# Five instruction orders and the PSUM bank choice of a two-layer mixed kernel drawn anew

**Profile.** How to read it: one execution, slowest core, us unless ns; L and a number is a source line. 1 busy time by engine, 2 the same in 40 slices (tenths; PEclk the granted TensorE clock), 3 DMA queues, 4 the chain that set the end, 5 groups by cost and what they waited for, 6 DMA issues and landing times.

```text
span 729.0 us, 20842 instructions; the slowest of 8 cores (719.5 to 729.0 us)
## 1 busy us (share of the span) xinstructions
PE 653.7 (90%) x8308; PEld 485.0 (67%) x8393; DVE 532.9 (73%) x1260; ACT 475.1 (65%) x929; POOL 338.2 (46%) x398
## 2 busy tenths in 40 slices
...
GB/s 157 189 169 107 94 41 80 125 135 160 138 108 2 144 150 73 80 60 31 197 157 193 222 184 132 66 115 178 126 137 132 158 82 76 123 145 126 107 33 73
DMA packets 37847, 87.57 MB, mean 120 GB/s; under 512 B 7279, under 2 KB 12655, under 8 KB 36086
## 3 DMA queue, kind: packets, MB, share of 16 engines
...
q0 software_dynamic: 4912, 18.23, 16.0%
...
...
## 4 chain that ended last, share of the span: by engine, by line
PE 54%; DMA 12%; DVE 11%; POOL 8%; ACT 7%; issue 6%; SPq 1%; POOLq 0%; DVEq 0%; ACTq 0%
PE psb L643 17%; PE psb L638 10%; PE psb L668 6%; PE psb L1004 5%; DMA t_xb<-xp 3%; DVE t_EA L1389 3%; DMA t_EA<-xp 2%; PE psb L1069 2%; DMA t_EA<-hd 2%; POOL t_thp L1741 2%; DMA t_catA<-cd 2%; PE psb L868 1%; DMA hd<-t_hx 1%; DMA t_EA<-bnd 1%; ACT t_EA L1140 1%
## 5 line engine op out<-in xcount | busy, mean ns | idle before, releaser
L1389 DVE SCALAR_TENSOR_TENSOR t_EA<-psb,t_par,t_EA 128x256 f32<-128x256 f32 x288 | 118.4, 474 | 12.0 <-ACT t_EA L1140 11.3
L668 PE MATMUL psb<-t_EA,t_Wab 128*128 128x259 bf16 x768 | 100.8, 281 | 1.8 <-DVE t_EE L1526 1.0
L1741 POOL TENSOR_TENSOR t_thp<-t_thp,t_EA 128x512 f32<-128x512 f32 (+1 forms) x54 | 63.9, 1184 | 49.4 <-ACT t_thp L1147 48.7
L668 PEld LDWEIGHTS psb<-t_EA,t_Wab 128*128 128x128 bf16 x768 | 73.5, 100 | 17.1 <-DVE t_EE L1526 1.4
L643 PE MATMUL psb<-t_Wab,t_EA 128*128 128x512 bf16 (+3 forms) x392 | 81.2, 349 | 4.0 <-DVE t_qnb L1405 0.9
L1762 POOL TENSOR_SCALAR t_rst<-t_st 128x1 f32<-128x1 f32 (+1 forms) x17 | 3.8, 221 | 146.5 <-ACT t_EA L1308 79.9
L638 PE MATMUL psb<-t_EA,t_Wab 128*128 128x128 bf16 (+1 forms) x1088 | 65.5, 218 | 0.8 <-DVE t_EA L1459 0.6
L638 PE MATMUL psb<-t_xb,t_Wab 128*128 128x128 bf16 (+1 forms) x1088 | 64.0, 217 | 1.7 <-DVE t_DT L1651 1.7
L638 PEld LDWEIGHTS psb<-t_xb,t_Wab 128*128 128x128 bf16 x1088 | 60.4, 98 | 5.2 <-issue 2.7
L638 PEld LDWEIGHTS psb<-t_EA,t_Wab 128*128 128x128 bf16 x1088 | 61.8, 98 | 2.8 <-DVE t_EA L1459 0.8
L643 PE MATMUL psb<-t_Wab,t_xb 128*128 128x512 bf16 (+1 forms) x252 | 60.1, 379 | 3.7 <-DVE t_DT L1651 1.8
...
## 6 DMA issues: line engine op xcount, KB each, us to landing
...
```

Source lines behind the costliest of these rows:

```text
L668: i = on.at(e.matmul(bank[b][:, 0:259], lhsT=WC(c)[:, j, k, :], rhs=XT[u % 2][:, k, :], start=(k == 0), stop=(k == 7)))
L1389: on.at(e.scalar_tensor_tensor(out=yv[k % 4], in0=bank[bk][:, r:r + 256], scalar=w, in1=yv[k % 4], op0=ALU.mult, op1=ALU.add)).then_inc(dv ...
L1741: on.at(e.tensor_tensor(out=pair_of(thp[:], W), in0=pair_of(thp[:], W), in1=pair_of(yv2(k), W), op=ALU.mult)).then_inc(pool_silu)
```

**Timings so far.**

| | before |
|---|---|
| median of 3 runs | 732.66 us (729.12 to 732.87) |
| profiled execution: span of the slowest core | 729.0 us (cores 719.5 to 729.0) |
| TensorE matmul busy | 653.7 us (90%), 8308 instructions |
| VectorE busy | 532.9 us (73%) |
| ScalarE busy | 475.1 us (65%) |
| GpSimd busy | 338.2 us (46%) |
| chain that ended last | TensorE 54%, DMA 12%, VectorE 11%, GpSimd 8%, ScalarE 7%, issue 6% |
| DMA | 87.57 MB, mean 120 GB/s |

**Task.**

```python
def ab_layer(h, norm_g, w_in, ...):
    z = rms_norm(h, norm_g) @ w_in                 # a_q a_k a_v a_g b_qkv b_g b_beta b_alpha
    o_a = swa_prompt(q, k, v, sinks) * silu(a_g)   # samples: swa_sample, from the cache
    c, new_hist = causal_conv(b_qkv, conv_hist, conv_w)
    o_b, s_new = gated_delta_rule(bq, bk, bv, beta, g, s0, chunk)
    o_b = rms_norm(o_b, o_norm) * silu(b_g)
    return h + concatenate([o_a, o_b]) @ w_out
def pool_layer(h, norm_g, w_in, w_grp, scale, w_out, hist, pos0):
    u, gate = split(rms_norm(h, norm_g) @ w_in)
    mixed = einsum(windowed_means(u) - u, w_grp) * scale
    return h + (mixed * silu(gate)) @ w_out
```

**Patch.** All five tables are written anew: the same steps, each once, in another order, and in TensorE's table with other banks (2,563 words before and after). No function is touched. The core of the diff, the first and last lines of the tables:

```diff
@@ -47,170 +47,168 @@
 ORDER_PE = """
-NB.0:0 PQ.0:1 NB.1:2 NB.2:3 PC.0.0.0:4 PC.1.0.0:5 MX:6 PC.1.0.1:7 PC.1.0.2:0 PC.1.0.3:2 PK.0:4 PK.1:3 PQ.1:5 PQ.2:7 PC.0.1.0:0
-PC.1.1.0:2 PK.2:1 PC.1.1.1:0 AT.0:4 MY:5 PC.1.1.2:3 AS.0.0.0:6 DT.0.0:5 AS.0.0.1:4 AS.0.0.2:2 AS.0.0.3:0 AS.0.0.4:5 PC.1.1.3:6
-PC.0.2.0:4 AS.0.1.0:2 AS.0.1.1:0 AS.0.1.2:3 NB.3:6 DY2.0:4 PC.1.2.0:7 AV.0.0:1 AT.1:5 PC.1.2.1:2 AS.0.1.3:1 AS.0.1.4:0 DG.0.0:3 G.0.0:1
-DV.0:3 DK.0.0:04 PC.1.2.2:1 PC.1.2.3:0 L1.0:4 AT.2:3 AV.0.1:7 G.0.1:2 G.1.0:1 NB.4:0 PQ.3:6 PC.2.0.0:5 PC.2.0.1:0 AS.1.0.0:2 AS.1.1.0:1
...
-EU.16.1:2 EO.14.0:1 EO.14.1:3 EP.15.0:7 EP.15.1:5 EG.16.0:4 EM.15.0:6 EM.15.1:0 EP.16.0:2 EP.16.1:7 EG.16.1:5 EM.16.0:2 EO.15.0:6
-EO.15.1:7 EM.16.1:0 EO.16.0:1 EO.16.1:3
+NB.0:7 NB.1:3 NB.2:6 PC.0.0.0:7 MX:2 PC.1.0.0:0 PC.1.0.1:5 PQ.0:2 PC.1.0.2:6 MY:0 PC.1.0.3:1 PK.0:5 PQ.1:7 PK.1:4 PC.0.1.0:1 PQ.2:6 AT.0:4
+PK.2:7 PC.1.1.0:2 PC.1.1.1:3 AS.0.0.0:5 PC.1.1.2:0 DT.0.0:4 AS.0.0.1:3 AS.0.0.2:5 AS.0.0.3:2 PC.1.1.3:4 AS.0.0.4:3 PC.0.2.0:5 AS.0.1.0:1
+PC.1.2.0:7 AS.0.1.1:0 AS.0.1.2:6 AV.0.0:5 DG.0.0:3 DY2.0:2 AS.0.1.3:1 AS.0.1.4:4 G.0.0:6 PC.1.2.1:0 AT.1:3 PC.1.2.2:1 DK.0.0:54 AV.0.1:2
+DV.0:5 PC.1.2.3:6 L1.0:3 NB.3:0 AS.1.0.0:4 G.0.1:5 G.1.0:2 LR.0.2:7 NB.4:3 AV.1.0:4 PQ.3:6 PC.2.0.0:1 PC.2.0.1:0 PK.3:7 AS.1.1.0:3 AT.2:5
...
+EP.15.0:2 EP.15.1:4 EG.16.0:7 EM.15.0:1 EO.14.0:6 EO.14.1:7 EP.16.0:4 EM.15.1:5 EG.16.1:0 EP.16.1:2 EM.16.0:6 EO.15.0:5 EO.15.1:7
+EM.16.1:1 EO.16.0:2 EO.16.1:4
 """
 ORDER_ACT = """
-NA.0 NB.0 PQ.0 NA.1 NA.2 NB.1 NB.2 PC.0.0.0 CA.0.0.0 CA.0.0.1 CA.0.0.2 CB.0.0.0 CA.0.0.3 CA.1.0.0 CA.1.0.1 CB.0.0.1 CA.1.0.2 CA.1.0.3
-CB.1.0.0 PK.0 PQ.1 PK.1 CB.1.0.1 NA.3 PC.0.1.0 PQ.2 PK.2 NB.3 CA.0.1.0 CA.0.1.1 CA.0.1.2 CA.0.1.3 CB.0.1.0 AT.0 CB.0.1.1 CA.1.1.0
...
-EP.16.0 EP.16.1 EG.16.0 EG.16.1
+NA.0 NB.0 NA.1 NA.2 NB.1 NB.2 PC.0.0.0 CA.0.0.0 CA.0.0.1 CA.0.0.2 CA.0.0.3 CB.0.0.0 CB.0.0.1 CA.1.0.0 CA.1.0.1 PQ.0 CA.1.0.2 CB.1.0.0
+CA.1.0.3 PK.0 PQ.1 PK.1 NA.3 PC.0.1.0 CB.1.0.1 NA.4 CA.0.1.0 CA.0.1.1 CA.0.1.2 CA.0.1.3 CB.0.1.0 PQ.2 AT.0 CB.0.1.1 CA.1.1.0 CA.1.1.1 MW
...
+EN.16 EU.15.0 EP.14.1 EU.15.1 EG.15.1 EU.16.0 EP.15.0 EU.16.1 EG.16.0 EP.15.1 EP.16.0 EG.16.1 EP.16.1 SB.8.1
 """
 ORDER_DVE = """
-NB.0 MX NB.1 NB.2 TP.0.0.0.0 TP.0.0.0.1 TP.0.0.0.2 TP.0.0.1.0 TP.0.0.1.1 TP.0.0.1.2 TP.1.0.0.0 TP.1.0.0.1 TP.1.0.0.2 TP.1.0.1.0
-TP.1.0.1.1 TP.1.0.1.2 PK.0 PK.1 PN.0 PN.1 PK.2 TP.0.1.0.0 TP.0.1.0.1 TP.0.1.0.2 MY MZ TP.0.1.1.0 TP.0.1.1.1 TP.0.1.1.2 TP.1.1.0.0
...
-EO.14.1 EG.16.0 EG.16.1 EM.16.0 EM.16.1 EO.15.0 EO.15.1 EO.16.0 EO.16.1
+MX NB.0 NB.1 NB.2 MY TP.0.0.0.0 TP.0.0.0.1 TP.0.0.0.2 TP.0.0.1.0 TP.0.0.1.1 TP.0.0.1.2 TP.1.0.0.0 TP.1.0.0.1 TP.1.0.0.2 PK.0 TP.1.0.1.0
+PK.1 TP.1.0.1.1 TP.1.0.1.2 PN.0 PN.1 MZ TP.0.1.0.0 TP.0.1.0.1 TP.0.1.0.2 TP.0.1.1.0 TP.0.1.1.1 TP.0.1.1.2 MW TP.1.1.0.0 TP.1.1.0.1
...
+EO.15.1 EO.16.0 EO.16.1
 """
 ORDER_POOL = """
-LD.5 NA.0 LD.12 LD.13 LD.2 LD.1 LD.7 LD.0 LD.6 LD.3 LD.8 LD.4 NA.1 NA.2 HO.0.0 CB.0.0.0 CB.0.0.1 CB.1.0.0 PK.0 PK.1 HO.0.1 NA.3 CB.1.0.1
-CB.0.1.0 LD.9 LD.10 CB.0.1.1 MZ PK.2 CB.1.1.0 HA.2 HO.0.2 CB.1.1.1 CB.0.2.0 DY3.0 CB.0.2.1 NA.4 DK.0.0 L1.0 LD.11 CB.1.2.0 CB.1.2.1 NA.5
-NA.6 PK.3 CB.2.0.0 KD.0.0 CB.2.0.1 PK.4 CB.2.1.0 SW CB.2.1.1 DY3.1 SK.0 SK.1 KD.1.0 DK.1.0 DK.1.1 SK.2 NA.7 L1.1 SK.3 CB.2.2.0 HA.3 HA.4
...
+LD.7 LD.1 NA.0 LD.0 LD.12 LD.2 LD.13 NA.1 LD.5 LD.6 LD.3 NA.2 LD.8 LD.4 HO.0.0 CB.0.0.0 CB.0.0.1 CB.1.0.0 PK.0 PK.1 NA.3 HO.0.1 CB.1.0.1
+MZ NA.4 CB.0.1.0 LD.9 CB.0.1.1 LD.11 PK.2 CB.1.1.0 LD.10 HO.0.2 CB.1.1.1 DY3.0 CB.0.2.0 CB.0.2.1 HA.2 DK.0.0 CB.1.2.0 CB.1.2.1 NA.5 L1.0
+KD.0.0 PK.3 CB.2.0.0 NA.6 CB.2.0.1 HA.3 PK.4 CB.2.1.0 SW CB.2.1.1 DY3.1 SK.0 CB.2.2.0 DK.1.0 SK.1 DK.1.1 KD.1.0 L1.1 SK.2 NA.7 SK.3 HA.4
...
 """
 ORDER_SP = """
-LI.0 LI.3 LI.7 LI.2 LI.6 LI.4 LI.5 LI.1 NA.1 NA.2 HO.0.2 NA.3 NA.4 MX PK.0 LI.8 SW CB.2.1.3 NA.5 CB.2.0.3 AC.0 SK.0 NA.6 SK.1 SK.3 SK.2
-AC.1 GI.0 CI.1 CB.2.2.3 AC.2 RI.2.1 RI.2.0 RI.2.2 NA.7 SO CB.3.0.3 NA.8 CB.3.1.3 CB.3.2.3 RI.3.1 CI.0 AC.3 RI.3.0 RI.3.2 CB.4.0.3
...
-SB.8.1 O.15.0 O.15.1 EO.11.1 O.16.0 O.16.1 EO.12.1 EO.13.1 EU.15.1 EU.16.1 EO.14.1 EO.15.1 EO.16.1
+LI.7 LI.3 LI.1 LI.4 LI.0 LI.6 LI.2 LI.5 NA.1 NA.2 NA.3 NA.4 AC.0 CB.2.0.3 LI.8 MX SW CB.2.1.3 GI.0 PK.0 SK.0 RI.2.1 CI.0 NA.6 NA.5 SK.1
+HO.0.2 CB.2.2.3 NA.8 AC.1 AC.2 NA.7 RI.2.0 GI.1 SK.2 RI.2.2 SO CB.3.1.3 CB.3.0.3 SK.3 RI.3.1 CB.3.2.3 AC.3 RI.3.0 GI.2 NA.10 CB.4.0.3
...
+EO.11.1 O.16.0 O.16.1 EO.12.1 EO.13.1 EU.15.1 EU.16.1 EO.15.1 EO.14.1 EO.16.1
 """
```

More of the change, by code:

```diff
@@ L54 @@
[L54 to L57, removed]
@@ new lines @@
+PC.2.0.2:2 PC.2.0.3:1 LX.0.2:54 PQ.4:0 LR.0.4:4 PC.2.1.0:5 LX.0.4:41 LR.0.8:4 AV.1.1:3 PC.2.1.1:2 DT.1.0:6 AS.2.0.0:1 LX.0.8:77 DW.0.0:3
+PK.4:4 AS.2.0.1:5 DT.1.1:1 AC.0:7 AV.2.0:2 PC.2.1.2:6 PC.2.1.3:7 G.2.0:5 PC.2.2.0:1 G.1.1:2 PC.2.2.1:0 SW:76 DY2.1:4 DG.1.0:3 G.2.1:4
+SK.0:7 NB.5:0 AS.2.1.0:1 AT.3:3 AS.2.1.1:6 DG.1.1:2 DV.1:6 DK.1.0:23 AS.3.0.0:7 DK.1.1:50 PC.2.2.2:1 PC.2.2.3:4 PQ.5:2 SK.1:7 AS.3.0.1:5
+AS.3.1.0:6 AT.4:3 AS.3.1.1:0 L1.1:5 NB.6:6 PK.5:4 AV.2.1:7 LR.1.2:1 AC.1:5 PQ.6:3 LX.1.2:67 SK.2:1 LR.1.4:5 AS.4.0.0:0 AV.3.0:1 LX.1.4:50
@@ new lines @@
+AS.4.0.1:7 SK.3:1 LR.1.8:6 PC.3.0.0:0 PC.3.0.1:6 LX.1.8:17 AC.2:5 PC.3.0.2:4 LR.1.16:2 PC.3.0.3:7 SO:1 LX.1.16:60 PC.3.1.0:2 LR.1.32:5
+PC.3.1.1:6 G.3.0:1 AV.3.1:4 LX.1.32:57 PC.3.1.2:0 PK.6:2 LC1.1:5 PC.3.1.3:7 LC2.1:5 DT.2.0:6 G.4.0:4 AV.4.0:0 DW.1.0:1 DW.1.1:5 PC.3.2.0:7
+DT.2.1:6 PC.3.2.1:1 SA.1.0:34 AS.4.1.0:0 G.3.1:6 AS.4.1.1:3 PC.3.2.2:4 SB.1.0:10 AV.4.1:5 AT.5:6 G.4.1:3 NB.7:7 AS.5.0.0:6 DY2.2:1 NB.8:5
+AS.5.0.1:2 PC.3.2.3:7 AC.3:0 DG.2.0:1 AS.5.1.0:5 AS.5.1.1:0 SA.1.1:21 AT.6:6 DG.2.1:5 DK.2.0:40 DK.2.1:27 PQ.7:5 SB.1.1:10 PC.4.0.0:4
@@ new lines @@
+L1.2:6 PC.4.0.1:2 AS.6.0.0:0 AS.6.0.1:6 AV.5.0:1 G.5.0:3 LR.2.2:6 PK.7:0 LX.2.2:17 LR.2.4:4 DV.2:1 AS.6.1.0:6 PC.4.0.2:2 AV.5.1:7
+PC.4.0.3:4 AS.6.1.1:5 PC.4.1.0:0 LX.2.4:36 PC.4.1.1:5 LR.2.8:1 AT.7:2 PC.4.1.2:3 AC.4:4 G.6.0:6 LX.2.8:47 PC.4.1.3:2 PC.4.2.0:4 LR.2.16:7
+PQ.8:0 AC.5:5 PK.8:1 OC.0.0:7 PC.4.2.1:2 LX.2.16:37 AV.6.0:5 LR.2.32:6 G.5.1:3 PC.4.2.2:7 NB.9:4 PC.4.2.3:6 LX.2.32:20 AS.7.0.0:5 G.6.1:1
+LC1.2:7 NB.10:2 AS.7.0.1:6 LC2.2:7 AV.6.1:0 DT.3.0:5 G.7.0:3 DW.2.0:2 DW.2.1:6 PC.5.0.0:0 PC.5.0.1:4 PC.5.0.2:1 SA.2.0:23 AS.7.1.0:7
@@ new lines @@
+PC.5.0.3:5 OC.1.0:0 DT.3.1:6 PQ.9:3 PC.5.1.0:4 AT.8:7 PK.9:2 SB.2.0:15 PC.5.1.1:0 AS.7.1.1:1 O.0.0:6 PC.5.1.2:5 G.8.0:4 AS.8.0.0:7 DY2.3:6
+PC.5.1.3:0 G.7.1:1 DG.3.0:2 AC.6:7 AV.7.0:3 DG.3.1:5 AS.8.0.1:6 DK.3.0:27 PQ.10:0 DK.3.1:35 AV.7.1:2 DV.3:3 AS.8.1.0:7 AS.8.1.1:6 L1.3:5
+SA.2.1:74 AV.8.0:2 PC.5.2.0:5 AT.9:7 LR.3.2:6 PC.5.2.1:3 LX.3.2:64 AS.9.0.0:2 LR.3.4:1 AS.9.0.1:6 SB.2.1:74 AS.9.1.0:2 LX.3.4:61 G.8.1:7
+NB.11:6 PC.5.2.2:4 AV.8.1:1 AS.9.1.1:5 LR.3.8:3 PC.5.2.3:6 NB.12:2 LX.3.8:57 PK.10:1 LR.3.16:2 G.9.0:3 LX.3.16:75 PC.6.0.0:2 AC.7:5 AC.8:4
@@ new lines @@
+LR.3.32:6 PC.6.0.1:5 PC.6.0.2:3 LX.3.32:64 PC.6.0.3:7 LC1.3:0 PQ.11:1 LC2.3:2 DT.4.0:0 DW.3.0:4 AV.9.0:5 DW.3.1:6 PC.6.1.0:2 PC.6.1.1:0
+PK.11:7 AT.10:4 AV.9.1:3 DT.4.1:6 G.10.0:5 G.9.1:2 PC.6.1.2:4 PC.6.1.3:6 AS.10.0.0:5 NB.13:0 G.10.1:1 AS.10.0.1:5 PC.6.2.0:7 NB.14:3
+PC.6.2.1:0 AS.10.1.0:2 PQ.12:4 DY2.4:3 PK.12:5 AV.10.0:6 AS.10.1.1:1 DG.4.0:2 PC.6.2.2:3 PC.6.2.3:7 DG.4.1:0 AC.9:1 G.11.0:2 AT.11:6
+AV.10.1:1 PQ.13:0 AS.11.0.0:3 PC.7.0.0:6 PC.7.0.1:7 AS.11.0.1:5 PK.13:4 AS.11.1.0:1 AT.12:5 AS.11.1.1:2 DK.4.0:31 DK.4.1:62 PC.7.0.2:7
@@ new lines @@
+AV.11.0:5 AS.12.0.0:3 AS.12.0.1:6 AC.10:1 PC.7.0.3:2 AS.12.1.0:3 AV.11.1:5 L1.4:1 O.0.1:6 LR.4.2:1 PQ.14:3 LX.4.2:75 AC.11:2 PC.7.1.0:0
+LR.4.4:1 AS.12.1.1:6 PC.7.1.1:4 PC.7.1.2:7 LX.4.4:51 PK.14:6 LR.4.8:2 PC.7.1.3:5 PC.7.2.0:4 LX.4.8:20 PC.7.2.1:1 DV.4:0 G.12.0:2 G.11.1:7
+AV.12.0:1 PC.7.2.2:5 PC.7.2.3:0 AT.13:1 G.12.1:4 NB.15:2 NB.16:5 AS.13.0.0:0 AS.13.0.1:1 AS.13.1.0:0 AV.12.1:1 PC.8.0.0:5 PC.8.0.1:2
+LR.4.16:0 AS.13.1.1:3 OC.1.1:7 O.1.0:1 LX.4.16:67 PC.8.0.2:0 LR.4.32:4 AT.14:7 PC.8.0.3:6 O.1.1:2 PQ.15:4 SA.3.0:73 PK.15:5 AV.13.0:2
@@ new lines @@
+AS.14.0.0:7 PQ.16:1 OC.2.0:2 AV.13.1:7 SB.3.0:06 PC.8.1.0:3 O.2.0:2 PC.8.1.1:6 PK.16:5 G.13.0:2 G.14.0:0 AC.12:2 AS.14.0.1:7 AS.14.1.0:4
+PC.8.1.2:2 PC.8.1.3:6 PC.8.2.0:7 PC.8.2.1:1 G.13.1:5 SA.3.1:43 AS.14.1.1:6 PC.8.2.2:0 LX.4.32:72 G.14.1:6 SB.3.1:35 PC.8.2.3:1 AT.15:2
+G.15.0:7 LC1.4:5 AS.15.0.0:4 AS.15.0.1:3 AV.14.0:5 OC.2.1:6 O.2.1:1 AC.13:0 AV.14.1:4 AS.15.1.0:2 G.16.0:3 AT.16:1 AS.15.1.1:5 O.3.0:6
+DT.5.0:7 AV.15.0:4 LC2.4:2 AS.16.0.0:5 DT.5.1:0 DW.4.0:1 AS.16.0.1:6 DW.4.1:4 AV.15.1:5 G.15.1:2 OC.3.0:7 AS.16.1.0:1 AC.14:6 O.3.1:4
@@ new lines @@
+SA.4.0:05 O.4.0:6 G.16.1:7 DY2.5:4 SB.4.0:50 AS.16.1.1:1 DG.5.0:4 DG.5.1:3 O.4.1:0 DK.5.0:42 DK.5.1:63 O.5.0:5 SA.4.1:43 E2.0:2 L1.5:6
+O.5.1:5 SB.4.1:20 AV.16.0:1 EU.0.0:4 LR.5.2:7 EG.0.0:1 OC.3.1:7 E2.1:0 LX.5.2:63 EU.0.1:4 LR.5.4:0 EU.1.0:3 EG.0.1:1 LX.5.4:36 EP.0.0:2
+LR.5.8:7 DV.5:5 EP.0.1:3 EP.1.0:6 LX.5.8:02 O.6.0:4 LR.5.16:0 EM.0.0:7 E2.2:5 EM.0.1:2 EU.1.1:1 LX.5.16:70 O.6.1:6 LR.5.32:3 EO.0.0:0
+LX.5.32:46 EU.2.0:3 AV.16.1:0 LC1.5:1 EO.0.1:7 LC2.5:2 DT.6.0:4 EP.1.1:1 OC.4.0:2 DW.5.0:5 DW.5.1:6 EG.1.0:3 DT.6.1:5 O.7.0:7 EG.1.1:2
```

(40 more changed lines are left out.)

198 lines of the change are left out of this document (65 added, 133 removed).

**Outcome.** Change in run time: +1.6%.

| | before | after |
|---|---|---|
| median time | 732.76 us | 746.67 us |
| ratio to before | | 1.0161, 95% interval 1.0118 to 1.0205 |
| profiled execution: span of the slowest core | 729.0 us | 738.8 us (the execution took 740.36) |
| all cores of the profiled execution | 719.5 to 729.0 us | 722.4 to 738.8 us |
| TensorE matmul busy, slowest core | 653.7 us | 663.7 us |

The forecast was 727.5 us; the kernel became slower. The median of after is over four executions, one of which (819.38 us) ran with four cores at a lower clock throughout; the ratio is formed of the three others, 740.36, 743.61 and 749.73 us. Further down the changed kernel is measured once more, in a later session, with a smaller loss: 734.69 us, ratio 1.0056.

What follows compares the result with a forecast made beforehand. TensorE was taken to limit the middle, and prompt tile 1's load the start. Terms: 5 us off for PC.0.0.0, 2 on for q projection, 3 off for waits, 1 on for middle and end: 727.7; predicted 727.5 us, between 718 and 737.

Steps and rivals of the forecast that it cites:

- The start: First 30 us, TensorE busy 4.21 us, held by prompt tile 1's load: PC.0.0.0 starts 3 to 7 us earlier, 5 counted.
- prompt tile 1, issued last: SyncE's load, eighth of eight, lands at 30.0 us; TensorE idles 11.09 us until 33.33; new order issues it third.
- hang on tile 2: TensorE's new order needs tile 2's transposes before PC.0.0.0; the load, now seventh of eight, lands at 25 to 28 us.
- The q projection of the sample tile: At the start, 3.62 us before, no longer hidden in TensorE's idle time: costs about 2 us at a higher clock.
- The later weights: Weights kv, c1 and q come later, which can give part of the gain back as waits at 30 to 50 us.
- 3 off from fewer waits between 30 and 200 us: TensorE idles 25.6 us between 30 and 200 us; fewer waits there save 3 us.
- 1 on for the middle and the end: TensorE is the limit mid-kernel, busy 96.98 us from 200 to 300; the newly drawn order loses 1 us.
- The strongest way to the other side: Weights land late, first projections wait, new bank waits take 1% of the middle: 740 us; slower by over 0.5%: 0.17.

**Why the prediction was wrong.**

**The main cause.** The kernel was first measured at 746.67 us against 732.76, ratio 1.0161, because SyncE's new order issues one load too late for the TensorE that now arrives earlier. It is the last of the three loads that bring the convolved q, k and v of unit 2 (tiles 3 and 4) back: 256 KB of v, step RI.2.2. It sits behind two input loads, two stores, the load of q, a load that itself waits for a store to land (5.95 us in the chain of waits), and one more store. TensorE stands still for it before the transposes of unit 2 (step DT.2.0), for 1.2 to 2.9 us on six cores and for 9.0 and 11.2 us on the two others, where v landed only 10.7 and 12.4 us after its issue. Within these two waits the clock fell to 1.2 GHz, and it stayed there for the first 3.5 us of work. The time is that of the slowest core: core 0, with the wait of 11.2 us, ran 738.8 us, and the slowest of the six cores without a long wait 732.1. With the q and v loads moved forward in SyncE's order and nothing else touched, the kernel took 732.25 us, ratio 1.0007.

**The start: right in direction, the term too small, and another load in the way.** The prediction gave 5 us for an earlier first projection of the convolution (PC.0.0.0); it came 8 to 13 us earlier, at 22.6 to 26.7 us on the eight cores instead of 33.0 to 35.5. It was right that prompt tile 1, issued last, had held the start and that its new place in SyncE's order frees it. It was wrong that TensorE would then hang on tile 2, landing at 25 to 28 us: the start waits for the cb table with the identity, which lands at 17.8 to 21.9 us. The q projection of the sample tile was put at 2 us and took 1.92 on core 0. The later weights cost TensorE waits of 2.7 to 7.2 us in total before 45 us. With only the first 104 us in the new order the kernel took 722.77 us, ratio 0.990, which is 7.3 us less.

**"3 off from fewer waits between 30 and 200 us": the step that failed.** The prediction took the 25.6 us for which TensorE idled in that stretch as something that a lead would shrink. On the slowest core it grew to 30.6 us. The new steps from 104 to 170 us cost 0.9%, about 6.4 us (ratio 0.9987 with the first 170 us in the new order against 0.9900 with the first 104), of which up to 2 may come from the joint of the two orders. The prediction looked at the start of SyncE's order alone, and not at the loads that the middle of TensorE's order waits for. Before, v had landed 2.1 to 3.8 us when TensorE reached the transposes, so there was no idle time to see and no row to warn of it. In the changed kernel TensorE is there 8 to 15 us earlier, at 151 to 157 us, and v is issued only 2 to 12 us earlier, at 149 to 155. Moving the loads forward takes the ratio from 1.0161, or from the 1.0056 of the second measurement, to 1.0007.

**"1 on for the middle and the end": too small.** With the first 174 us in the old order and the rest in the new the kernel took 735.05 us, ratio 1.0075, 5.5 us more. On one core TensorE is busy 3.2 us less from 174 to 350 us. The waits there up to 450 us are each under 2 us and weren't taken apart, so the cause of this part stays open.

**The strongest way to the other side** named late weights and new bank waits. That its size (740 us) was near is luck: the late weights cost 2.7 to 7.2 us of idle time before 45 us and still left a gain of 7.3 us. The profile doesn't tell a wait for a bank from another wait for the engine that reads it, and the choice of banks alone wasn't tried, so what the banks cost stays open.

**The size isn't fixed.** A second measurement of the same kernel in a later session gave 734.69 us, ratio 1.0056, with waits of 0.6 to 3.0 us for v in the profiled execution, a clock of 1.2 GHz for 3.4 or 6.8 us around them on four of the eight cores, and no long stall. So about 0.6% is the cost of the new order that stayed, and it is about the sum of its parts: 1.0% less at the start, 0.9% and 0.75% more behind it. That the long stall makes the rest of the first 1.6% is shown for the one profiled execution (740.36 us), where it is on the slowest core, and not for the two others (743.61 and 749.73). What makes the stall long stays open. The 1 MB load of layer two's weights, which GpSimd's new order had moved from 253.52 us to about 150, is a suspect and no more. In three profiled executions with the two loads in these places, v was issued within 0.5 us of it seven times: it landed after 12.4 and 10.7 us in two of them and after 3.8 to 5.3 us in the five others, one of which had the two loads 0.01 us apart. With only the 1 MB load put back to its old place the kernel took 735.19 us, ratio 1.0053, no better than the second measurement, and v landed after 4.8 to 5.7 us. SyncE's own three loads right behind v (1.25 MB) are another suspect, and weren't moved.

The Trainium skill, "DMA: Bandwidth & Descriptors", section "Issuing engines are not separate DMA queues", says that transfers issued by SyncE, ScalarE and GpSimd run on the same 16 DMA engines and interleave. By that, another issuing engine gives no shelter. The 12.4 us for 256 KB beside GpSimd's 1 MB fit it; the landings of 3.8 to 6.1 us on 22 of 24 cores beside the same 1 MB show that such traffic alone doesn't make a load late. The Trainium skill, "DMA: Bandwidth & Descriptors", section "Queues, rings and completion order", says that the write that raises a transfer's semaphore lands only after every earlier write of that DMA engine, across its queues. By that, v's semaphore may have to wait for those writes of the 1 MB that went ahead of it. On core 0 both did land together (153.86 + 12.5 = 166.4, 154.26 + 12.4 = 166.7); on core 2 v landed 1.9 us ahead of the 1 MB, and elsewhere further ahead, so the runs don't show whether this is what made v late.
